# eps moved into ScalarE's bias, and two pieces of work around the final norm given to GpSimd

**Trace summary.** One profiled execution on the slowest core, in us unless ns is written; L12 is line 12 of the kernel. 1 busy time (PEld: TensorE's weight loads), 2 busy tenths in 40 slices (PEclk: granted clock), 3 DMA queues, 4 the chain that ended last, 5 costly groups with the idle time before them and its releaser, 6 DMA issues.

```text
span 380.4 us, 8635 instructions; the slowest of 8 cores (378.3 to 380.4 us)
## 1 busy us (share of the span) xinstructions
PE 358.9 (94%) x3648; PEld 348.9 (92%) x3648; DVE 320.6 (84%) x322; ACT 282.0 (74%) x355; POOL 4.5 (1%) x9
## 2 busy tenths in 40 slices
PE   2999999999999989999899999999999999999992
PEld 2999998999899989998799999999999999899992
DVE  2548889897998799888998977988888887899995
ACT  3468669866887588659878777868686878788862
POOL 4000000000000000000000000000000000000000
PEclk9999999999999999999999999999999999999997
DMA  7999999999999999999999999999999999999933
GB/s 207 317 326 340 333 344 332 348 322 345 327 329 341 331 335 328 325 345 340 335 334 341 332 332 308 321 345 342 339 331 338 339 339 331 334 335 330 332 125 119
DMA packets 18183, 121.71 MB, mean 320 GB/s; under 512 B 2272, under 2 KB 2656, under 8 KB 3808
## 3 DMA queue, kind: packets, MB, share of 16 engines
q1 hardware_dynamic: 18144, 121.15, 95.1%
HBM read 119.89 MB, written 1.25 MB: 318 GB/s over the span
## 4 chain that ended last, share of the span: by engine, by line
DMA 84%; PE 10%; DVE 2%; ACT 1%; SPq 1%; issue 1%; DVEq 0%; ACTq 0%
DMA raw<-w_in_dram 56%; DMA xg<-w_in_dram 15%; DMA in_m<-w_in_dram 8%; PE ps L416 6%; DMA raw<-w_out_dram 5%; PE ps L421 3%; DVE lo L835 1%; ACT hi L645 1%; DVE xg L1116 1%; ACT hi L653 1%; SPq L365 0%; SPq L384 0%; SPq L361 0%; DVEq L158 0%; SPq L376 0%
## 5 line engine op out<-in xcount | busy, mean ns | idle before, releaser
L835 DVE TENSOR_TENSOR lo<-raw,hi 128x2048 bf16<-128x2048 f32 x74 | 169.1, 2289 | 30.4 <-ACT hi L653 25.2
L416 PE MATMUL ps<-x_op,hi 128*128 128x272 f32 (+2 forms) x1216 | 166.6, 293 | 5.2 <-ACT hi L653 4.9
L416 PEld LDWEIGHTS ps<-x_op,hi 128*128 128x128 f32 x1216 | 156.9, 188 | 7.8 <-ACT hi L653 5.4
L653 ACT ACTIVATE hi<-raw 128x2048 fp32r<-128x2048 f32 x63 | 120.5, 1913 | 40.5 <-DMA raw<-w_in_dram 36.3
L421 PE MATMUL ps<-x_bf,lo 128*128 128x136 bf16 (+2 forms) x1216 | 79.7, 224 | 0.0
L421 PEld LDWEIGHTS ps<-x_bf,lo 128*128 128x128 bf16 x1216 | 72.8, 98 | 2.5
L416 PE MATMUL ps<-m_op,hi 128*128 128x272 f32 x256 | 35.6, 292 | 0.4 <-ACT hi L645 0.3
L645 ACT ACTIVATE hi<-raw 128x1024 fp32r<-128x1024 f32 x30 | 30.1, 1050 | 7.7 <-DMA raw<-w_out_dram 4.7
L416 PEld LDWEIGHTS ps<-m_op,hi 128*128 128x128 f32 x256 | 32.8, 188 | 1.1 <-ACT hi L645 0.9
L835 DVE TENSOR_TENSOR lo<-xg,hi 128x2048 bf16<-128x2048 f32 x12 | 27.5, 2290 | 5.7 <-ACT hi L653 5.6
L835 DVE TENSOR_TENSOR lo<-in_m,hi 128x2048 bf16<-128x2048 f32 x12 | 27.5, 2288 | 3.7 <-ACT hi L653 3.7
(11 more groups left out here) (118 smaller groups left out, 257.3 us busy)
## 6 DMA issues: line engine op xcount, KB each, us to landing
raw<-w_in_dram SPq DMA_DIRECT2D x58, 1024.0 KB, 9.6
raw<-w_proj_dram SPq DMA_DIRECT2D x14, 1024.0 KB, 9.2
in_m<-w_in_dram SPq DMA_DIRECT2D x11, 1024.0 KB, 9.4
xg<-w_in_dram SPq DMA_DIRECT2D x11, 1024.0 KB, 9.1
raw<-w_out_dram SPq DMA_DIRECT2D x10, 1024.0 KB, 9.5
in_x<-w_out_dram SPq DMA_DIRECT2D x4, 1024.0 KB, 9.6
in_y<-w_out_dram SPq DMA_DIRECT2D x2, 1024.0 KB, 9.1
x<-x_t_dram SPq DMA_DIRECT2D x2, 608.0 KB, 6.0
```

The source lines that it names most:

```text
L416: return nc.tensor.matmul(out[:, 0:2 * w].rearrange("p (h n) -> p h n", h=2), hi[:, PART[n] % R_HI, k * P:(k + 1) * P], op, start=first, s ...
L653: nc.scalar.activation(hi[:, n % R_HI, 0:cols], raw(w, 0, cols), ACT.Copy).then_inc(hi_made, 1)
L835: nc.vector.tensor_tensor(lo[:, n % R_LO, 0:cols], raw(w, 0, cols), f32(hi[:, n % R_HI, 0:cols]), ALU.subtract).then_inc(lo_made, 1)
```

**Starting point.**

| | us |
|---|---|
| device time, median of 3 executions | 393.48 (393.07 to 393.64) |
| span of the profiled execution, core 7 | 380.4 |
| spans of the eight cores | 378.3 to 380.4 |
| PE busy | 358.9 (94%) |
| DVE (VectorE) busy | 320.6 (84%) |
| ACT (ScalarE) busy | 282.0 (74%) |
| POOL (GpSimd) busy | 4.5 (1%), 9 instructions |

**Computes.**

```python
EPS = 1e-6
def rmsnorm(x, g):
    xf = x.astype(jnp.float32)
    r = lax.rsqrt(jnp.mean(xf * xf, axis=-1, keepdims=True) + EPS)
    return (xf * r * g.astype(jnp.float32)).astype(x.dtype)

# layer: h = rmsnorm(x, norm_g) ... x = x + einsum('btd,de->bte', merged, w_out)
# trunk: return rmsnorm(x, final_norm_g), ...
```

**Modification.** The eps matmul at the head of both sums of squares goes; ScalarE takes eps as the bias of its guess, and the first Newton instruction adds it to the total. GpSimd adds the two halves of `square_sum`, so that TensorE multiplies one half in place of two. GpSimd also scales the last five of the sixteen tiles of `yg`, which were VectorE's fourth chunk, and SyncE stores them when GpSimd has made them, behind the three others.

```diff
-    Y_CHUNKS = ((0, 2), (2, 4), (6, 5), (11, 5))
+    Y_CHUNKS = ((0, 2), (2, 4), (6, 5))
+    Y_SHARED = sum(Y_CHUNKS[-1])
...
-        eps_part = tile("eps_part", [TOK])
+        eps = tile("eps", [1])
...
             for c, (k0, n) in enumerate(Y_CHUNKS):
                 sp.wait_ge(y_made, c + 1)
                 sp.dma_start(y_t[:, k0:k0 + n, :], yg[:, k0:k0 + n, :]).then_inc(stored, 16)
-            sp.wait_ge(stored, 16 * (2 + len(Y_CHUNKS)))
+            sp.wait_ge(y_end_made, 1)
+            sp.dma_start(y_t[:, Y_SHARED:KD, :], yg[:, Y_SHARED:KD, :]).then_inc(stored, 16)
+            sp.wait_ge(stored, 16 * (3 + len(Y_CHUNKS)))
...
-            nc.gpsimd.memset(eps_part[:, :], EPS * D / P)
+            nc.gpsimd.memset(eps[:, :], EPS)
...
+            pool.wait_ge(res_square_added, NJ - 3)
+            nc.gpsimd.tensor_tensor(square_sum[:, 0, :], square_sum[:, 0, :], square_sum[:, 1, :], ALU.add) \
+                .then_inc(square_halves_added, 1)
+            pool.wait_ge(rstd_step, 6)
+            pool.wait_ge(res_scaled, 2 * NJ)
+            own = yg[:, Y_SHARED:KD, :]
+            r = rstd[:, 0:MAIN].rearrange("p (k n) -> p k n", k=1).broadcast_to([P, KD - Y_SHARED, MAIN])
+            nc.gpsimd.tensor_tensor(own, own, r, ALU.mult).then_inc(y_end_made, 1)
...
             pe.wait_ge(ones_set, 1)
-            nc.tensor.matmul(total, ones[:, :], eps_part[:, :], start=True, stop=False)
...
-                    m = nc.tensor.matmul(total, ones[:, :], x_square[:, c % R_SQUARE, k, :], start=False,
+                    m = nc.tensor.matmul(total, ones[:, :], x_square[:, c % R_SQUARE, k, :], start=k0 + k == 0,
...
-            pe.wait_ge(res_square_added, NJ - 3)
-            nc.tensor.matmul(total, ones[:, :], eps_part[:, 0:MAIN], start=True, stop=False)
-            for c in range(2):
-                nc.tensor.matmul(total, ones[:, :], square_sum[:, c, :], start=False, stop=False)
+            pe.wait_ge(square_halves_added, 1)
+            nc.tensor.matmul(total, ones[:, :], square_sum[:, 0, :], start=True, stop=False)
...
-                nc.scalar.activation(rstd[:, 0:w], total, ACT.Abs_reciprocal_sqrt, scale=1.0 / D) \
+                nc.scalar.activation(rstd[:, 0:w], total, ACT.Abs_reciprocal_sqrt, bias=eps[:, :], scale=1.0 / D) \
...
-                nc.vector.scalar_tensor_tensor(t, total, -0.5 / D, r, ALU.mult, ALU.mult).then_inc(rstd_step, 1)
+                nc.vector.scalar_tensor_tensor(t, total, EPS * D, r, ALU.add, ALU.mult).then_inc(rstd_step, 1)
                 dve.wait_ge(rstd_step, 3 * norm + 1)
-                nc.vector.tensor_tensor(t, t, r, ALU.mult).then_inc(rstd_step, 1)
+                nc.vector.scalar_tensor_tensor(t, t, -0.5 / D, r, ALU.mult, ALU.mult).then_inc(rstd_step, 1)
```

More of the change, by code:

```diff
@@ L310, in hybrid_stream_step @@
         res_square_added = sem("res_square_added")
+        square_halves_added = sem("square_halves_added")
         y_total = sem("y_total")
         y_made = sem("y_made")
+        y_end_made = sem("y_end_made")
         stored = sem("stored")
```

**Estimate beforehand.** The change was taken to act in the last 9 us, on the chain of waits through sum of squares, scaling and stores. A cost of 0.9 to 1.3 us less 0.45 us gave plus 0.6 us, 394.1 us, between 392.9 and 395.1 us.

**Outcome.** About level: a run takes 0.25% more time than it did.

| | before | after |
|---|---|---|
| device time, median of 10 executions each | 393.35 us (392.86 to 393.92) | 394.55 us (393.72 to 394.90) |
| ratio after to before | | 1.0025, 95% interval 1.0013 to 1.0037 |

The medians of all executions differ by 1.20 us, 0.31%. The ratio in the table leaves out the executions of the changed kernel that count as slow, so it rests on four of them with a median of 394.32 us; by it the changed kernel is slower by a quarter of a per cent, 0.97 us. The spans of the two profiled executions cannot be subtracted: the one before was 380.4 us, the one after 392.4 us. The view by core of the changed kernel shows why.

A forecast was written before the change was run, and what follows sets the result against it.

The forecast's parts named there:

- The shorter sum of squares gains 0.45 us: End of the kernel: eps matmul and one half leave the chain, 0.28 + 0.23 = 0.51 us, of which about 0.45 us arrives.
- GpSimd and VectorE scale in series: Final scaling: 1.8 + 1.3 = 3.1 us in turns, GpSimd between VectorE's first and second chunk.
- the rival place, behind VectorE's last chunk: Final scaling: GpSimd only gets in there, last store leaves at 378.2 us, sum near 393.6 us; no chance of its own.
- The last store is issued 0.9 us later, and the last two crowd together: Final stores: third at about 378.2 us, fourth at 378.6 instead of 377.7 us; costs 0.9 to 1.3 us.
- The opening and the GpSimd addition are free: Opening's eps matmul is off the path; GpSimd's add of halves starts some four microseconds before use, not waited for.
- most likely within 0.2%: Whole kernel: chance 0.50 of a time within 0.2%, 0.40 slower by over 0.2%, 0.10 faster by over 0.2%.
- If both engines worked side by side: Final scaling, strongest way to the other side: last store 0.4 us earlier, gains add to 0.8 us, 392.7 us.

**Why the prediction was right in its main mechanism and too low in its size.**

The main cause of the measured plus 1.20 us is the final scaling shared with GpSimd: VectorE and GpSimd do not work side by side there but in turns, so eleven tiles on VectorE take 3.27 us where sixteen took 2.63 us. GpSimd goes in between VectorE's first and second chunk, so the second of the four stores is issued 2.52 us after the start of the scaling in place of 1.11 us, and the DMA engines stand idle until it comes; from then on they are busy without a break, and the end of the kernel moves with it. With the shared scaling as the only change the kernel took 394.84 us, against 393.23 us for the kernel before that ran beside it; with everything else of the change and the scaling on VectorE alone, 393.21 us. What makes the two exclude one another is VectorE's second input from SBUF: with that input read from PSUM, and GpSimd's instruction unchanged, VectorE's part took 1.84 us and the kernel 393.56 us.

Point by point:

- *The shorter sum of squares gains 0.45 us: 0.51 us leave the chain, most of it arrives.* The mechanism held, the size did not: the trace shows 0.27 us. The matmuls that left took 0.46 us, as the half that stays takes 0.28 us and not 0.23. Two terms of 0.09 us each were missing. The eps tile as ScalarE's bias makes the guess of the reciprocal root take 0.37 us instead of 0.28 us, on the chain; the prediction counted nothing for it. And the last four matmul instructions take 0.57 us in place of 0.48 us; the likely reason is that TensorE, with its backlog gone, waits for ScalarE's last square (it ends at 383.61 us, they start at 383.59 us). By the Trainium skill, page "ScalarE: Activation LUTs", section "What ACT_TABLE_LOAD costs", each per-partition pointer operand adds about 93 ns to an activation; the traces agree, with 0.37 against 0.28 us.
- *GpSimd and VectorE scale in series, with GpSimd getting in between VectorE's first and second chunk.* Right, on all eight cores; the rival place, behind VectorE's last chunk (393.6 us), did not occur. Forecast were 3.1 us, measured 3.27: GpSimd worked 1.47 us behind the first chunk where 1.3 us were scaled up from its multiply in the opening. By the Trainium skill, page "SBUF — State Buffer", section "SBUF: two separate sides", VectorE and GpSimd share one pair of ports, given as an exclusive lock for a whole instruction, where a VectorE instruction has two SBUF inputs and GpSimd's reads SBUF; the run with the second input in PSUM agrees, with 1.84 against 3.27 us.
- *The last store is issued 0.9 us later, and the last two crowd together; 0.9 to 1.3 us in all.* This is the term that was mis-sized most, and it followed the wrong store. The issue of the last one moved by 1.02 us, but the end of the span moved by 1.41 us against the start of the scaling, as much as the second store did (1.11 to 2.52 us). The prediction had the cause of that, 1.3 us of GpSimd ahead of VectorE's second chunk, and left the idle DMA engines out. With GpSimd's tiles stored second in place of last the second store was issued at 1.94 us, and the end came 0.44 us earlier (median of the eight cores); the time was 394.10 us.
- *The opening and the GpSimd addition are free.* The addition took its turn with VectorE too (two subtractions in 2.64 us in place of 2.35 us), at a point where TensorE did not wait for them. With all parts but the shared scaling the kernel took 393.21 us, against 393.23 us, so no loss is seen.
- *The sum: plus 0.6 us, 394.1 us, most likely within 0.2%.* The traces give minus 0.27 plus 1.41, 1.14 us, and the time plus 1.20 us by the medians, 394.55 us, or 0.97 us by the ratio. The forecast had the direction and a range that held the time, but the two errors of size, 0.18 us too much gained and 0.36 us too little lost (1.05 us were put into the sum), both went the same way, and together they put the likeliest case on the wrong side of the 0.2% line (measured 0.25%, with an interval from 0.13% to 0.37% that does not settle the side).
- *If both engines worked side by side, the last store would leave 0.4 us earlier: 392.7 us.* With VectorE's second input read from PSUM they did, and the kernel took 393.56 us: not 0.8 us less than the kernel before but 0.33 us more, a difference within the spread of executions, with an extra VectorE step of 0.22 us in it. This step of the prediction failed: it let an earlier last store end the kernel earlier. The DMA engines were busy without a break from the second store on, and moved the 1.11 MB until 4.5 us after the start of the scaling with a last store issued at 2.24 us, and, with all scaling on VectorE, until 4.6 us with one issued at 2.66 us.

What stays open is whether the 0.27 us that the shorter sum of squares gains in the trace reach the time: with everything but the shared scaling the median was 0.02 us under the kernel before, where the spread of executions hides 0.3 us. That the second store sets the end is read from the traces of all these kernels; no run moved it alone.

**What to carry to other kernels.**

Before a piece of an elementwise stage is given to an idle GpSimd, look for a place where it already runs beside VectorE, and compare VectorE's shortest and longest time for the same instruction: 0.46 and 1.47 us in the opening said that the two would add up and not overlap. With VectorE's second input in PSUM the two did overlap here. But first ask which store the end hangs on: where the queue is busy from the second store on, an earlier last store gained nothing here, and a later second store cost its whole delay of 1.41 us. And an operand that looks free, like a bias tile, has its price where the instruction stands on the chain.

**What the runs showed of the hardware that was not expected.**

- In every timed execution with a record of its clocks, of the kernel before as of the others, at least four of the eight cores ran with a mean granted clock of about 0.92 and needed 389 to 394 us, while cores at 0.99 needed 376 to 382 us (leaving out the one execution of 418.98 us). The lower clock came in pairs of cores and not by dies: in the profiled execution with the shared scaling alone, cores 0 and 1 had 0.99 and cores 2 and 3 of the same die 0.92. On the changed kernel's core 3 the mean was 0.81 of 2.4 GHz between 40 and 160 us, with TensorE busy all the time, and 1.00 from 200 us on. So the profile of before, with all cores near 0.995 and its chain of waits mostly on weight transfers (DMA 84%), shows another limit than the executions that set the metric very likely had; the changed kernel's page, taken at 0.92, has 92% of the chain on TensorE.
- A GpSimd instruction that is ready gets in between two VectorE instructions that stand queued without a gap: in all three kernels with the shared scaling from SBUF it went right behind the first chunk. By the reading above, the time that an engine waited counts as busy in its record: 1.87 us for GpSimd's instruction, of which 0.40 waiting, and 2.13 us for VectorE's second chunk, which took 0.72 us in the kernel before.
